# Dilated attention branches that read kept, transposed q and k instead of transposing them again

### What is the reference?

```python
def dilated_branch(q, k, v, rel_table, window, dil):
    ...
    qb = jnp.pad(q, pad).reshape(b, n_blk, Q_BLOCK, dil, h, e)
    ...
    kw = key_windows(k)
    vw = key_windows(v)
    ...
    logits = jnp.einsum('bnirhe,bnjrhe->bnrhij', qb, kw).astype(jnp.float32) + bias
    ...
    p = jnp.exp(logits - m)
    denom = jnp.sum(p, axis=-1, keepdims=True)
    o = jnp.einsum('bnrhij,bnjrhe->bnirhe', (p / denom).astype(v.dtype), vw)

def expert_mlp(xb, wg, wu, wd):
    return (jax.nn.silu(xb @ wg) * (xb @ wu)) @ wd
```

### Which lines change?

- In branch 0 GpSimd copies each transposed tile, q in mirrored order, into `all_q` and `all_k`, which hold all 2048 positions (32 KB a partition each).
- In branches 1 and 2 nothing of q and k is loaded or transposed. ScalarE fills `q_t` and `k_t` from `all_q` and `all_k`, with a step of 4 or 16 elements.
- `p`, the exponentials' buffer, moves into the part of the raw expert weights that is free then. ScalarE's and GpSimd's attention loops are written out in full. The biases of branches 1 and 2 are loaded at two places rather than one.
- In the projection's last chunk the square root and the two products around it come one step earlier.
- The router's weights and the experts' gate and up weights have 8 neighbouring rows to a partition, so VectorE writes the normalised rows in permuted order, with a step of 128 elements.

```diff
+                        if i == 3 and last:
+                            pool.wait_ge(sqrt_done, c + 1)
+                            pool.wait_ge(iu_done, c + 1)
+                            pool.tensor_tensor(inp[:, :, :], inp[:, :, :], r[:, :, :], ALU.mult
+                                               ).then_inc(drive_done, 1)
...
-                    if n == 8:
+                    if n == (7 if last else 8):
...
+                    if n == 6 and last:
+
+                        dve.wait_ge(a2_done, c + 1)
+                        dve.wait_ge(th_done, CT * c + CT)
+                        dve.scalar_tensor_tensor(out=r[:, :, :].rearrange("p k n -> p (k n)"),
+                                                 in0=hs[:, :, :].rearrange("p k n -> p (k n)"), scalar=1.0,
+                                                 in1=r[:, :, :].rearrange("p k n -> p (k n)"), op0=ALU.add,
+                                                 op1=ALU.mult).then_inc(d2_done, 1)
...
-        p = s.sb("p", [P, 4, HU, 2 * QB])
+        p = spare.rearrange("p (j h n) -> p j h n", j=4, h=HU)
+        all_q = s.sb("all_q", [P, 4, SEQ])
+        all_k = s.sb("all_k", [P, 4, SEQ])
...
+        def unrolled(body):
+
+            for b in range(NB):
+                for i in range(NG):
+                    body(b, NG * b + i, i, i == 0 and b != 1)
+
+        def sub_rows(all_t, b, i, j):
+
+            v = all_t[:, :, :].rearrange("p c (n q d) -> p c n d q", d=BRANCHES[b][1], q=QB)
+            return v[:, :, j, i, :] if b == 1 else v[:, :, 0, TT * i + j, :]
+
+        def turned(b, i, j):
+
+            return (b, NG - 1 - i, TT - 1 - j)
...
-                    wait(sync, kT, TT * (G - 1) + j + 1)
-                    if not (isinstance(G, int) and G == 0 and j == 0):
+                    if b == 0 and not (isinstance(G, int) and G == 0 and j == 0):
+                        wait(sync, kT, TT * (G - 1) + j + 1)
...
+            def keep(T):
+
+                rows = slice(T * P, (T + 1) * P)
+                turned_rows = slice((TILES - 1 - T) * P, (TILES - T) * P)
+                pool.wait_ge(qT_ev, T + 1)
+                pool.tensor_copy(all_q[:, :, turned_rows], q_t[:, T % 2, :, :]).then_inc(q_kept, 1)
+                pool.wait_ge(kT_ev, T + 1)
+                pool.tensor_copy(all_k[:, :, rows], k_t[:, T % TT, :, :]).then_inc(k_kept, 1)
+
             def body(b, G, i, peeled):
-                opposite = mirror(pool, b, G)
+                opposite = (b + 1) * NG - 1 - G
                 for j in range(TT):
+                    if TT * G + j + 1 < TILES:
+                        keep(TT * G + j + 1)
...
-            def next_evacuation(T, j, G, hq):
-
+            def next_evacuation(T, hq):
+
+                b, i, j = T // TILES, T // TT % NG, T % TT
+                if b == 0:
+                    if hq == 0:
+                        act.wait_ge(qT, T + 1)
+                        wait(act, qk_done, 2 * (T - 1))
+                        wait(act, q_kept, T - 1)
+                        act.activation(q_t[:, j % 2, :, :], t_ps[:, :, :], ACT.Copy, scale=gqk[:, 0:1]
+                                       ).then_inc(qT_ev, 1)
+                    else:
+                        act.wait_ge(kT, T + 1)
+                        wait(act, k_kept, T - TT + 1)
+                        act.activation(k_t[:, j, :, :], t_ps[:, :, :], ACT.Copy).then_inc(kT_ev, 1)
+                    return
+                rows = TT * (j + 1) if b == 1 else TILES
                 if hq == 0:
-                    act.wait_ge(qT, T + 1)
-                    wait(act, qk_done, 2 * (T - 1))
-                    act.activation(q_t[:, j % 2, :, :], t_ps[:, :, :], ACT.Copy, scale=gqk[:, 0:1]
-                                   ).then_inc(qT_ev, 1)
+                    act.wait_ge(qk_done, 2 * (T - 1))
+                    act.wait_ge(q_kept, min(TILES, max(rows, T - 1)))
+                    act.activation(q_t[:, j % 2, :, :], sub_rows(all_q, *turned(b, i, j)), ACT.Copy).then_inc(qT_ev, 1)
                 else:
-                    act.wait_ge(kT, T + 1)
-                    act.activation(k_t[:, j, :, :], t_ps[:, :, :], ACT.Copy).then_inc(kT_ev, 1)
+                    act.wait_ge(qk_done, 2 * (T - 2))
+                    act.wait_ge(k_kept, min(TILES, max(rows, T - TT + 1)))
+                    act.activation(k_t[:, j, :, :], sub_rows(all_k, b, i, j), ACT.Copy).then_inc(kT_ev, 1)
 
             for hq in range(2):
-                next_evacuation(0, 0, 0, hq)
+                next_evacuation(0, hq)
...
-                    following(pe, b, G, k, next_transposes)
+                    if b == 0 and j + 1 < TT:
+                        next_transposes(T + 1, j + 1, G, hq)
+                    elif b == 0 and not (isinstance(G, int) and G == NG - 1):
+                        next_transposes(T + 1, 0, G + 1, hq)
...
-            sync.dma_start(wr[:, :, 0:GROUPS], wr_g[0].rearrange("(k p) n -> p k n", p=P)).then_inc(router_in, 16)
-            sync.dma_start(wr[:, :, GROUPS:], wr_e[0].rearrange("(k p) n -> p k n", p=P)).then_inc(router_in, 16)
+            sync.dma_start(wr[:, :, 0:GROUPS], wr_g[0].rearrange("(p k) n -> p k n", p=P)).then_inc(router_in, 16)
+            sync.dma_start(wr[:, :, GROUPS:], wr_e[0].rearrange("(p k) n -> p k n", p=P)).then_inc(router_in, 16)
...
-                    dve.scalar_tensor_tensor(out=h_t[:, jb, :], in0=x_t[:, jb, :], scalar=st[:, 5:6],
-                                             in1=gf[:, :], op0=ALU.mult, op1=ALU.mult).then_inc(hn_done, 1)
+                    dve.scalar_tensor_tensor(out=h_t[:, jb, :].rearrange("p (k q) -> p q k", q=P),
+                                             in0=x_t[:, jb, :].rearrange("p (q k) -> p q k", q=P),
+                                             scalar=st[:, 5:6], in1=gf[:, :].rearrange("p (q k) -> p q k", q=P),
+                                             op0=ALU.mult, op1=ALU.mult).then_inc(hn_done, 1)
...
-    return ap[0][bass.ds(e, 1), :, :].rearrange("a (k p) n -> (a p) k n", p=P)
+    v = ap[0][bass.ds(e, 1), :, :]
+    if ap.shape[-2] == DM:
+        return v.rearrange("a (p k) n -> (a p) k n", p=P)
+    return v.rearrange("a (k p) n -> (a p) k n", p=P)
```

More of the change, by code:

```diff
@@ L405, in body @@
                     i = n - NR
-                    if i == 4:
+                    if i == 4 and not last:
                         pool.wait_ge(sqrt_done, c + 1)
@@ L674, in body @@
                         z_scale(c, i)
-                    if n == 7:
+                    if n == 7 and not last:
                         dve.wait_ge(a2_done, c + 1)
@@ L794, in skewed, with attend @@
     return bass.AP(toeplitz.tensor, b * TW, [[1, P], [len(BRANCHES) * TW, HEADS], [1, 2 * QB]])
-def attend(nc, toeplitz, qkv, attn_o, w_out, w_raw, early):
+def attend(nc, toeplitz, qkv, attn_o, w_out, w_raw, spare, early):
     NB = len(BRANCHES)
@@ L820, in attend @@
         o_ps = s.ps("o_ps", [P, HEADS, HD])
-        bias_in = s.sem("bias_in")
+        bias_in = [s.sem(f"bias_in{b}") for b in range(1, NB)]
         qk_loaded = [s.sem(f"qk_loaded{j}") for j in range(TT)]
@@ L828, in attend @@
         kT_ev = s.sem("kT_ev")
+        q_kept = s.sem("q_kept")
+        k_kept = s.sem("k_kept")
         qk_done = s.sem("qk_done")
@@ L840, in attend, with groups @@
         block = s.block()
-        def groups(engine, body):
+        def groups(engine, body, between=None):
             body(0, 0, 0, True)
-            with engine.Fori(1, NG) as G:
+            if between:
+                between(0)
+            with engine.Fori(1, NG - 1) as G:
                 body(0, G, G, False)
+            body(0, NG - 1, NG - 1, False)
+            if between:
+                between(1)
             with engine.Fori(NG, 2 * NG) as G:
                 body(1, G, G - NG, False)
+            if between:
+                between(2)
             body(2, 2 * NG, 0, True)
@@ L884, in tile_rows @@
             return v.rearrange("a q c -> (a q) c")
[L886 to L892, removed]
         def mirrored_rows(t, b, i, opposite, j):
@@ L918, in body @@
                                    ).then_inc(v_loaded[j], 16)
-                if b == 0 and peeled:
-                    for n in range(1, NB):
-                        sync.dma_start(bias[:, n - 1, :, :], skewed(toeplitz, n)).then_inc(bias_in, 16)
                 if b < 2:
@@ L925, in body, with load_bias @@
                                    .rearrange("a p n -> (a p) n")).then_inc(wo_in, 16)
-            groups(sync, body)
+            def load_bias(b):
+                if b < 2:
+                    sync.dma_start(bias[:, b, :, :], skewed(toeplitz, b + 1)).then_inc(bias_in[b], 16)
+            groups(sync, body, load_bias)
             sync.wait_ge(wo_in, 16 * KM)
@@ L937, in body @@
                                    ).then_inc(stored[j], 16)
-            groups(pool, body)
+            keep(0)
+            unrolled(body)
             for j in range(TT):
@@ L969, in body @@
```

(14 more changed lines are left out.)

### What does the profiler show before the change?

How to read it: one execution, slowest core, us unless ns; L and a number is a source line. 1 busy time by engine, 2 the same in 40 slices (tenths; PEclk the granted TensorE clock), 3 DMA queues, 4 the chain that set the end, 5 groups by cost and what they waited for, 6 DMA issues and landing times. The chain is left out here.

```text
span 2194.8 us, 37128 instructions
## 1 busy us (share of the span) xinstructions
PE 1972.5 (90%) x10834; PEld 1650.0 (75%) x10835; DVE 1309.0 (60%) x2295; ACT 1077.9 (49%) x1830; POOL 610.0 (28%) x667
## 2 busy tenths in 40 slices
PE   6989999899699998838999838999999999999995
PEld 4778777777699887737887727878888888788884
DVE  4464553635355555457788657885646677765562
ACT  3453445434476667652222226774545566654551
POOL 2150522405100000014333332452222333422231
PEclk9999999999799999778999959999999999999998
DMA  5235343332444444445565228999778799997772
GB/s 171 77 130 177 103 156 105 120 120 87 160 142 137 136 144 146 135 153 181 183 214 172 97 95 295 373 371 321 234 226 257 244 316 357 320 314 207 234 263 48
DMA packets 202994, 423.70 MB, mean 193 GB/s; under 512 B 16707, under 2 KB 68931, under 8 KB 202924
## 3 DMA queue, kind: packets, MB, share of 16 engines
q1 hardware_dynamic: 181852, 357.56, 46.9%
q0 software_dynamic: 21072, 65.26, 11.2%
HBM read 349.96 MB, written 72.81 MB: 193 GB/s over the span
## 5 line engine op out<-in xcount | busy, mean ns | idle before, releaser
L978 ACT ACTIVATE b_p<-b_sc,b_ow 128x256 f32<-128x256 f32 (+1 forms) x384 | 172.4, 450 | 110.5 <-DVE b_ow L1021 102.3
L568 DVE TENSOR_TENSOR a_w_lo<-a_w_raw,a_w_hi 128x512 fp32r<-128x512 f32 x160 | 129.9, 861 | 141.5 <-ACT a_w_hi L456 140.5
L2109 DVE TENSOR_TENSOR e_d_lo<-routing_raw,e_d_hi 128x2048 fp32r<-128x2048 f32 x64 | 145.2, 2291 | 55.9 <-ACT e_d_hi L2039 55.7
L2109 DVE TENSOR_TENSOR e_g_lo<-routing_raw,e_g_hi 128x2048 fp32r<-128x2048 f32 x64 | 144.8, 2289 | 45.8 <-ACT e_g_hi L2039 44.6
L2183 PE MATMUL e_g_ps<-e_g_hi,e_x_lo 128*128 128x512 f32 x376 | 149.1, 396 | 24.7 <-DVE e_x_lo L2114 17.9
L714 PE MATMUL a_mm_ps<-a_w_hi,a_hn_lo 128*128 128x512 f32 x384 | 154.9, 404 | 13.7 <-DVE a_w_lo L568 13.6
L2109 DVE TENSOR_TENSOR e_u_lo<-routing_raw,e_u_hi 128x2048 fp32r<-128x2048 f32 x64 | 144.8, 2288 | 18.2 <-ACT e_u_hi L2039 18.2
L2183 PE MATMUL e_y_ps<-e_d_hi,e_m_lo 128*128 128x512 f32 x376 | 151.4, 403 | 4.3 <-issue 2.9
L2183 PE MATMUL e_u_ps<-e_u_hi,e_x_lo 128*128 128x512 f32 x376 | 151.3, 402 | 1.2 <-DVE e_u_lo L2109 1.2
L1077 PE MATMUL b_o_ps<-b_v_in,b_pt 128*128 128x64 f32 x1200 | 151.7, 279 | 0.1
L716 PE MATMUL a_mm_ps<-a_w_hi,a_hn_hi 128*128 128x512 f32 x384 | 150.2, 391 | 0.0
(11 more groups left out here) (282 smaller groups left out, 4702.2 us busy)
## 6 DMA issues: line engine op xcount, KB each, us to landing
routing_raw<-expert_w_gate SPq DMA_DIRECT2D x64, 1024.0 KB, 9.6
routing_raw<-expert_w_up SPq DMA_DIRECT2D x64, 1024.0 KB, 11.9
routing_raw<-expert_w_down SPq DMA_DIRECT2D x64, 1024.0 KB, 11.2
a_w_raw<-w_in SPq DMA_DIRECT2D x40, 1024.0 KB, 5.5
b_qk_in<-qkv SPq DMA_DIRECT2D x47, 512.0 KB, 4.2
attn_o<-b_ow POOLq DMA_DIRECT2D x48, 264.0 KB, 4.4
c_ob<-attn_o SPq DMA_DIRECT2D x48, 264.0 KB, 5.3
qkv<-a_z SPq DMA_DIRECT2D x24, 512.0 KB, 2.8
```

The source lines that it names most:

```text
L568: dve.tensor_tensor(w_lo[:, j, piece(q), :], w_raw[:, j, piece(q), :], w_hi[:, j, piece(q), :].bitcast(F32), ALU.subtract).then_inc(wlo_do ...
L978: act.activation(p[:, k % 4, x, w:], sc[:, k % 2, x, w:], ACT.Exp, scale=-1.0, bias=ow[:, j, D_ATTN + h:D_ATTN + h + 1], accum_out=ow[:, j ...
L2109: dve.tensor_tensor(lo[:, c, :], raw[:, c, :], hi[:, c, :].bitcast(F32), ALU.subtract).then_inc(done, 1)
```

### How fast was the old version?

| what | before |
|---|---|
| time, median of 3 runs | 2198.41 us (2198.3 to 2208.81) |
| the profiled execution: time, span | 2196.31 us, 2194.8 us |
| granted TensorE clock, mean | 0.953 |
| busy over the span | TensorE 90%, weight loads 75%, VectorE 60%, ScalarE 49%, GpSimd 28% |
| attention, from the first transpose to the last for q and k | 557.8 to 946.1 us |
| branch 1 and branch 2, as windows | 700 to 854 us, 854 to 953 us |
| DMA of half an expert's weights, median from issue to landing | gate 9.6 us, up 11.9 us, down 11.2 us |
| DMA packets | 202994, 423.70 MB |

### What did the forecast say?

TensorE was taken to bound branch 1, and after the change a loop through the engines branch 2. Attention's 34 us (28 + 12 - 6) + 4 + 2 - 2 = 38 us off 2198.4 gave 2160 us, range 2136 to 2188.

### What happened to the run time?

Change in run time: -2.5%.

| | before | after |
|---|---|---|
| time, median | 2198.36 us (2193.89 to 2208.81) | 2145.81 us (2143.07 to 2148.99) |
| ratio of the times | | 0.9749, 95% interval 0.9724 to 0.9774 |
| the profiled execution: span | 2194.8 us | 2141.5 us |
| attention: first transpose to start of the last product with v | 557.8 to 957.7: 399.9 us | 560.4 to 912.5: 352.1 us |
| mix: from there to the first product of the experts | to 1308.5: 350.8 us | to 1268.8: 356.3 us |

The kernel became 52.5 us faster, inside the forecast range. By the stage borders in the two traces, attention took 47.8 us less and the experts 14.2 less; the mix took 5.5 us more and the projection ended 2.6 us later.

What follows compares the result with a forecast made beforehand.

Steps and rivals of the forecast that it cites:

- I count about 12 us for the two dilated ones: Attention branches 1 and 2: removing waits for q and k from DRAM saves about 12 of 30.4 us over all branches.
- cost 6 us, together with the loop through the engines: Branch 2: 6 us taken off the saving for the loop through matmuls, VectorE and exponentials, and a lower clock.
- 0.44 us a unit, 28 us in all: Branches 1 and 2: removing four transposes in each of 64 units saves TensorE 0.44 us each, 28 us in all.
- At the old 578 ns its load is unchanged: Branches 1 and 2: ScalarE's 512-column copy, now stepped from SBUF, stays at 578 ns; its 107.33 us fit branch 1.
- the strongest way to end slower: Stepped ScalarE copies take about 2 us instead of 0.6, kernel about 2210 us; chance of ending slower 0.05.
- saves about 4 us: End of the projection: the earlier square root saves about 4 us of the scans' 8.0 us idle wait.
- I count 2 us: Experts: weights coming in longer pieces save 2 us, judged from landings of 11.2 us (down) against 11.9 (up).
- 2 us for the stepped write of the normalised rows: VectorE's write of the normalised rows with a step costs 2 us, VectorE having room.
- I read branch 1 as 154.00 us and branch 2 as 99.00: Trace windows behind the limits: TensorE busy 146.45 of 154.00 us in branch 1, 83.33 of 99.00 in branch 2.

### Why the prediction came out as it did

The range (2136 to 2188 us) held the measured 2145.8, and the direction was right, but the sum of 38 us got there by the wrong terms, with errors of opposite sign in it.

**What the gain is made of.** The main cause of the measured outcome is that TensorE no longer waits for the loads of q and k in branches 1 and 2, and no longer falls to the lower clock while it does. With those loads left out and every transpose kept, the attention stage fell from 399.9 to 363.3 us, 36.6 of the 47.0 us that the attention part of the change gives by itself, and 36.2 of them lay in branches 1 and 2. And with all loads and transposes kept, but each load of q and k issued ahead of v's load in the program of SyncE, which issues the loads, where it had stood behind a wait that was none of its own, the stage took 350.1 us and the kernel 2148.45 us (ratio 0.9754), level with the whole change (0.9749). That the two are level is chance: the early issue takes 35.8 us off branches 1 and 2 and 14.0 off the rest of the stage, where branch 0 loads as well; the attention part takes 42.5 and 4.5. What the change took away in branches 1 and 2 was in the main a late issue, and in branch 0 it leaves that issue as it was, with 6.9 us of waits for q and k. The change and an earlier issue in branch 0 were not tried together. What gives the 4.5 us outside the two branches stays open; the loops written out are one candidate.

**The step that failed: "I count about 12 us for the two dilated ones".** I took the 30.4 us of idle time in front of the transposes of all three branches for the most that the loads could cost, and counted 12 for branches 1 and 2, since a part would return as other waits. In the kernel before, branches 1 and 2 took 242.5 us, and 206.3 with the loads left out: 36.2. In sum nothing of the waits came back as others: TensorE's idle time in the two branches fell by 20.1 us, from 25.7 to 5.6. The other 16.1 us are TensorE's busy time, 216.8 and 200.7 us for the same matmuls, at a granted clock of 0.97 and 0.89 before and 1.00 and 0.99 then. The clock has two levels, 1.2 and 2.4 GHz, and in branch 2 it fell after TensorE had stood waiting for a load: four transposes took TensorE 0.66 us from 876.63 on, after an idle time of 2.34 us, and four at 880.11 took 1.06. I had written the lower clock of branch 2 down as something that would stay and cost 6 us, together with the loop through the engines; it came with the waits and went with them.

**"0.44 us a unit, 28 us in all" for the transposes.** Too large. Put back as idle work in the kernel with kept q and k, they cost 11.7 us of the stage: 10.1 in branch 1, 0.9 in branch 2. TensorE bounds only branch 1. In branch 2 ScalarE had become the limit, so that TensorE's time was free; against the kernel before with its loads merely issued earlier, branch 2 is even 3 us slower (85.5 against 82.5 us). The stepped copies hid a part of what the transposes are worth: with kept q and k and copies without a step, branches 1 and 2 took 188.9 us, 17.5 less than with the loads left out and the transposes kept. By these differences between traces, the attention part's 42.5 us in the two branches are 36.2 for the waits and 17.5 for the transposes, less 11.2 for the step.

**"At the old 578 ns its load is unchanged", of ScalarE's copies of q and k.** Wrong: 1127 and 1124 ns, where a copy of plain rows took 618. The step is the cause and not the source in SBUF, and it cost 11.7 us of the stage (352.9 against 341.2), 9.1 of them in branch 2. I had named the stepped copy as the strongest way to end slower, at 2 us a copy, a length for which I had no row; that was right in kind and too large by nearly three times in what it adds (0.5 us, not 1.4). The Trainium skill, SBUF — State Buffer, in the note on cachelines under "Door 1: The DMA port swizzle", has it that each access which crosses to a new line of 16 bytes pays a penalty. The trace agrees for both steps of this kernel, 16 and 64 bytes, at an equal price. The same note counts a stride of up to 4 fp32 as free; here the copies at a step of 4 elements (16 bytes) took 1127 ns against 618, and by this measurement they are not free.

**The projection, where the earlier square root "saves about 4 us".** No saving shows: the stage ended at 560.4 us after, and between 556.7 and 561.2 in the traces of kernels with the old projection, so a loss isn't shown either. The scans' wait of 8.0 us was gone, as forecast. But the GpSimd product of 4.87 us, moved forward, now ran beside VectorE's splitting of the last weights, and one piece of 0.86 us took 5.02; TensorE waited longer for the weights (6.7 us against 2.6 in the last 60 us), and the last copy of z came 5 us later. This rests on one trace; the earlier square root was not tried by itself.

**The expert weights in longer pieces, "I count 2 us".** 13.2 us in the experts' stage with the new layout of the weights alone. The comparison of landing times (11.2 us for the down weights, 11.9 for up) was the wrong row to ask: with the new layout the down weights, which it leaves as they were, landed in 8.8 us instead of 11.2, so a transfer's median landing depends on the others beside it. The windows with full DMA engines said it: 345 and 336 GB/s before, 360 and 354 with the new layout. A part was lost in the mix, where I had counted 2 us for the stepped write of the normalised rows and the stage took 5.9 us more: 2034 instead of 1280 ns for each of 16 tiles on VectorE is 12 us, so about half showed in the stage's time. That the write alone makes the 5.9 us is argued; the router weights' layout changed with it.

**The windows.** I read branch 1 as 154.00 us and branch 2 as 99.00. The first window also holds the beginning of branch 2: counted by the stores of the output, the branches took 135.0 and 107.6 us, and ScalarE was busy for 93.9 us in branch 1 and not for 107.33.

So terms of 28, 12, -6, 4, 2 and -2 stood for a net 47 in attention, none in the projection, 13 and -6. That the forecast of 38 us put the measured 52.5 inside its range was luck: the too large term for the transposes and the missing one for the step covered part of what was missing for the waits and the weights.

### What carries over to other kernels?

Before work is removed because an engine waits for its data, look at when the transfer was issued and what it stood behind. In a queue with one program, a load whose buffer is free waits with the load in front of it; here, moving that issue forward in all branches brought 49.8 us, and keeping all of q and k in SBUF 47.0. Count a wait of TensorE at more than its idle time where the granted clock falls with it (20.1 us of idle time and 16.1 of slower work here), and check a stepped copy's price before leaning on an engine that the change makes the next limit.

### What did the runs show of the hardware?

- ScalarE's copy of 128x512 float32 from SBUF: 618 ns for runs of 128 neighbours, about 1125 ns at a step of 4 or of 16 elements. From PSUM: 578 ns.
- VectorE's scaling with two tensors in and 128x1024 out: 1280 ns, and 2034 ns when it writes at a step of 128 elements.
- A VectorE instruction with two inputs in SBUF took 5.02 us next to a GpSimd product of 4.87 us, 0.86 us on average otherwise.
- Reading 8 neighbouring rows of 2 KB to a partition cut the packets of the whole kernel from 202994 to 153842 and raised the rate with full DMA engines from 345 and 336 to 360 and 354 GB/s.
- With the waits for the loads, branches 1 and 2 ran at a granted clock of 0.97 and 0.89, without them at 1.00 and 0.99; the same matmuls kept TensorE busy for 216.8 and for 200.7 us.
